# Projecting the first two groups of tokens without the modulation's shift, and adding its products to copied projections

## The chip, the cores and the metric

The kernel runs on the 8 cores of one Trainium2 chip. Each core takes one of the 8 batch entries (2048 tokens of 1024 channels), and the cores exchange nothing. The metric is the time in microseconds (us) of the slowest core for one execution. A core has TensorE (PE in the rows; PEld is its weight load), VectorE (DVE), ScalarE (ACT), GpSimd (POOL) and SyncE (SP). SP and POOL also issue DMAs; only POOL's DMAs convert float32 in memory to bf16 on chip.

## The reference, cut to what matters

```
mod = silu(c) @ w_ada + b_ada
shift_m, scale_m, gate_m, shift_f, scale_f, gate_f = split(mod, 6)
h = rms_norm(x, g_norm_mix) * (1.0 + scale_m) + shift_m
q_a, kv_a, k_rope, conv_in, gate_logits = split(h @ w_in)
q = rms_norm(q_a) @ w_q_up ;  k, v = rms_norm(kv_a) @ w_kv_up ; rotary on q and k parts
y_a = attention(q, k, v) @ w_attn_o
u, u_gate = split(conv_in)
z = u * sigmoid(u_gate)
y_b = silu(layer_norm(depthwise_conv(z, w_dw))) @ w_conv_out
x = x + gate_m * ((sigmoid(g_a) * y_a + sigmoid(g_b) * y_b) @ w_out)
x = x + gate_f * swiglu(rms_norm(x) * (1 + scale_f) + shift_f) ;  out = rms_norm(x)
```

## The kernel before, in words

Channels lie on the 128 partitions, in 8 chunks; tokens lie in the free dimension, in 4 groups (g = 0 to 3) of 512. A chunk of a group is one tile of 128x512.

**The front.** Everything up to attention is one list, `T.front`, that `front_order` writes by hand. Every engine walks the same list and takes from it what is its own, strictly in order; semaphores tie the engines together. The change is in this list and in the order of the DMAs. Its labels:
- `xs` (ACT squares a chunk of x), `xm` (PE sums the squares over channels, 8 matmuls for a group), `xr` (ACT makes the reciprocal root, an Ln and an Exp).
- `xn` (DVE: x times the root, 8 tiles to `hT`), `mods0` (PE: the products that give shift and scale, one column each; DVE adds the bias), `h` (times the gain with the scale, plus the shift: on DVE, for group 1 on ACT).
- `cu`, `ug` (PE: u and its gate, four chunks of each, 8 matmuls a chunk; `products` is one cu and one ug), `th` (ACT: tanh of ug), `glu` (DVE: z from th and cu); `gated` is th and glu, `pair` is products and gated.
- `kva`, `rmsk`, `rk`, `kvn` (PE product, PE sum of squares, ACT root, DVE scaling: the compressed key and value), `kr` and `rope` (rotary key), `qa`, `qs`, `qst`, `rq`, `qn` (the same for the query), `kn` and `v` (PE; ACT evicts kn in two halves, DVE evicts v), `dg` (DVE makes one of 16 diagonal weight tiles of the convolution).
- `sine`: ACT makes sines and cosines from angles that 9 DVE instructions on 64x1024 prepare, for each half.

PSUM has 8 banks, and `out` gives them to products in turn (`turn["n"] % 8`). A product waits until the bank's last user is evicted (`begin`).

**The loads.** SP loads x of group 0 (8 chunks) and the positions, waits for the third load of `w_ada` (`md2`), loads x of group 1, and later groups 2 and 3 (after `win4` and `win0`). POOL issues at once the four `w_ada` loads (`md0`, `md1` hold the shift, `md2`, `md3` the scale; four column chunks in each), waits until the third x chunk of group 1 has landed (`xl10`), and issues the nine `w_in` chunks (`win1`, `win5`, ... for cu and ug, `win0` for kva), then the smaller weights. The shuffles that put z into the convolution's layout follow on both queues.

The rest (attention over the groups, gates, output projection, SwiGLU) starts when the front is done and is not touched. The functions of the diff:

Of the kernel before, what the change touches and what calls it, by code (L numbers as in the profile page):

```python
# [18 lines left out]
GT = 512  # L19
# [123 lines left out]
def front_order(t):  # L143
# [120 lines left out]
    pair(1, 3)
    do("h", 2, range(8))
    do("dg", 0, (0,))
    kva(0)
    kva(1)
    rmsk(0)
# [12 lines left out]
    small("kn", 0, (0, 1))  # L282
# [4 lines left out]
    small("kn", 0, (2, 3))  # L287
# [18 lines left out]
    small("v", 1, (3,))  # L306
    kva(2)
# [260 lines left out]
def build_nc():  # L568
# [91 lines left out]
    ones = sb("ones", [128, 128], BF16)  # L660
    blk = sb("blk", [128, 128], BF16)
# [18 lines left out]
    def gcol(g):  # L680
# [6 lines left out]
                "caT", "consts", "zero", "rop", "csT", "gsT", "ghT",  # L687
# [5 lines left out]
    with contextlib.ExitStack() as stack:  # L693
# [15 lines left out]
        def shuffle(e, g, half, blocks, moved):  # L709

            for c in (2 * half, 2 * half + 1):
                b, n, _ = T.bank[("cu", g, c)]
                e.wait_ge(s["fr%d" % b], n)
            if g == 0:
                e.wait_ge(s["zero"], 4)
# [7 lines left out]
        def _(e):  # L723
# [10 lines left out]
            e.wait_ge(s["md2"], 16)  # L734
# [9 lines left out]
            for g in (2, 3):  # L744
                if g == 2:
                    e.wait_ge(s["win4"], 16)
                else:
                    e.wait_ge(s["win0"], 16)
# [3 lines left out]
            for a in (0, 2):  # L752
                for i in range(4):
                    shuffle(e, a + (i // 2 if a else i % 2), i % 2 if a else i // 2, (0, 1), "zsa")
# [28 lines left out]
        def _(e):  # L783
# [9 lines left out]
            for i in range(4):  # L793
                e.dma_start(out=kTm[:, 4 * i:4 * i + 4, :, :], in_=wada_d[4 * i:4 * i + 4].rearrange("j p k m -> p j k m")).then_inc(s["md%d" % i], 16)
            e.wait_ge(s["xl10"], 16)
            for i in (1, 5, 2, 6, 3, 7, 4, 8, 0):
                if i == 0:
                    e.wait_ge(s["xl3"], 32)
                e.dma_start(out=win9[:, i, :, :], in_=win_d[i]).then_inc(s["win%d" % i], 16)
            e.dma_start(out=wkr, in_=wkr_d).then_inc(s["wkr"], 16)  # L800
# [4 lines left out]
            e.wait_ge(s["xl13"], 32)  # L805
            e.dma_start(out=wcv, in_=wcv_d).then_inc(s["wcv"], 16)
            e.dma_start(out=wq, in_=wq_d).then_inc(s["wq"], 16)
            for a in (0, 2):
                for i in range(4):
                    shuffle(e, a + (i // 2 if a else i % 2), i % 2 if a else i // 2, (2, 3), "zsb")  # L810
# [38 lines left out]
        def _(e):  # L849
# [61 lines left out]
            for label in T.front:  # L911
# [15 lines left out]
                elif kind == "mods0":  # L927
                    b, _ = begin(("mods", 0))
                    for j in range(16):
                        if j % 4 == 0:  # L930
                            e.wait_ge(s["md%d" % (j // 4)], 16)
                        mod(j, b, kTm[:, j, :, :], j)
                elif kind in ("cu", "ug"):
# [4 lines left out]
                    for k in range(8):  # L938
                        if kind == "cu" and label[2] == 0 and k % 4 == 0:
# [3 lines left out]
                elif kind == "kva":  # L943
                    if g == 0:
                        e.wait_ge(s["win0"], 16)
                    lin(label, win9[:, 0, :, :], h(g))
# [65 lines left out]
            def PV_tiles(n):  # L1012
                e.wait_ge(s["exp"], n + 1)
# [104 lines left out]
        def _(e):  # L1118
# [33 lines left out]
            for label in T.front:  # L1152
# [451 lines left out]
```

## Time and profile before

| | |
|---|---|
| Median of 3 runs | 1157.25 us (1156.69 to 1158.59) |
| The profiled execution: its own time | 1157.64 us |
| Its span, first to last instruction, slowest core (core 4) | 1156.0 us (the cores: 1148.3 to 1156.0 us) |
| PE busy, DVE busy, ACT busy | 1079.2, 586.2, 531.5 us of the span |

The time is 1.6 us more than the span. An engine's busy share is the time in which it has an instruction running. Matmuls overlap, so a busy PE can still be a slow one; how many matmuls start in a stretch tells more. The times of the rows count from the span's start.

### The profile page before, as it was taken

How to read it: one execution, taken by the hardware profiler on the slowest of the kernel's cores; microseconds unless marked ns; L12 is line 12 of the kernel's file. 1: busy time of each engine (PE TensorE's matmuls, PEld its weight loads, DVE VectorE, ACT ScalarE, POOL GpSimd, SP SyncE). 2: the span in 40 equal slices, each digit the busy share in tenths (PEclk: the TensorE clock that was granted, in tenths of full speed). 3: DMA queues.
4: the chain of work that ended last, by engine and by line, in shares of the span. 5: the costliest groups of instructions: out<-in, count | busy, mean ns of one | idle time of the engine just before them, and what ended most of it. 6: DMA issues, size and time to landing. Idle time of an engine off the chain costs nothing.

```text
span 1156.0 us, 16863 instructions; the slowest of 8 cores (1148.3 to 1156.0 us)
## 1 busy us (share of the span) xinstructions
PE 1079.2 (93%) x5181; PEld 483.1 (42%) x5284; DVE 586.2 (51%) x723; ACT 531.5 (46%) x628; POOL 233.5 (20%) x379
## 2 busy tenths in 40 slices
PE   1599998999999999999899999999999899999994
PEld 0244443333444444444344444444444344444442
DVE  6438853688965666354643433113644644343114
ACT  2458675999999996222811111113222811111112
POOL 1117400000011012123411111242113321111322
PEclk9999999999999999999999999999999999999998
DMA  9995120000033444994464555347993454554324
GB/s 174 170 201 130 30 53 10 6 14 19 10 47 65 73 73 67 162 215 69 74 92 73 75 79 72 53 79 121 215 201 56 73 92 76 80 78 68 52 49 146
DMA packets 69315, 100.96 MB, mean 87 GB/s; under 512 B 20976, under 2 KB 28656, under 8 KB 69232
## 3 DMA queue, kind: packets, MB, share of 16 engines
q0 software_dynamic: 41024, 68.99, 38.9%
q1 hardware_dynamic: 27776, 30.10, 10.1%
q8 instruction: 49, 0.80, 0.3%
q10 hardware_dynamic: 432, 0.79, 0.2%
q14 instruction: 34, 0.28, 0.1%
HBM read 153.21 MB, written 8.39 MB: 140 GB/s over the span
## 4 chain that ended last, share of the span: by engine, by line
PE 89%; DMA 4%; ACT 3%; DVE 2%; issue 2%; POOL 0%; POOLq 0%; ACTq 0%; DVEq 0%; SPq 0%
PE psb L1099 25%; PE psb L873 21%; PE psb L1112 13%; PE psb L1005 9%; PE psb L1018 9%; PE psb L941 4%; DMA KV<-w_ada_c 3%; PE psb L985 3%; PE psb L906 1%; PE psb L1046 1%; DMA U<-x_t 1%; PE psb L920 1%; PE psb L952 1%; DVE U L1500 1%; PE psb L878 1%
## 5 line engine op out<-in xcount | busy, mean ns | idle before, releaser
L1144 ACT ACTIVATE tt<-psb 128x512 f32<-128x512 f32 x93 | 55.2, 597 | 193.1 <-PE psb L1099 110.6
L1005 PE MATMUL psb<-U,KV 128*128 128x512 bf16 x499 | 136.9, 381 | 7.5 <-ACT U L1210 4.1
L1099 PE MATMUL psb<-U,KV 128*128 128x512 bf16 x628 | 140.1, 381 | 0.7
L1485 DVE SCALAR_TENSOR_TENSOR U<-psb,small,U 128x512 f32<-128x512 f32 x64 | 48.0, 751 | 148.5 <-PE psb L1112 120.3
L1463 DVE RECIPROCAL tt<-psb 64x512 f32<-64x512 f32 x32 | 107.4, 3355 | 30.8 <-PE psb L1018 30.4
L1099 PE MATMUL psb<-U,wr 128*128 128x512 bf16 x420 | 95.2, 383 | 3.6 <-DVE tt L1505 3.0
L1099 PEld LDWEIGHTS psb<-U,KV 128*128 128x128 bf16 x640 | 63.0, 98 | 77.1 <-issue 2.7
L1210 ACT ACTIVATE U<-psb 128x1536 bf16<-128x1536 f32 x57 | 83.2, 1460 | 7.0 <-PE psb L1005 6.2
L1210 ACT ACTIVATE xha<-psb 128x1536 bf16<-128x1536 f32 x57 | 83.3, 1461 | 4.6 <-PE psb L1005 4.0
L1210 ACT ACTIVATE sqa<-psb 128x1536 bf16<-128x1536 f32 (+1 forms) x57 | 82.9, 1454 | 3.6 <-PE psb L1005 2.9
L1144 ACT ACTIVATE wq<-psb 128x512 f32<-128x512 f32 x50 | 29.8, 598 | 115.6 <-PE psb L1099 76.3
L1242 ACT ACTIVATE U<-U 128x512 bf16<-128x512 f32 x32 | 20.1, 629 | 132.9 <-DVE U L1485 132.9
L1112 PE MATMUL psb<-KV 128*128 128x512 bf16 x347 | 77.0, 379 | 0.3
L1005 PEld LDWEIGHTS psb<-U,KV 128*128 128x128 bf16 x512 | 44.5, 97 | 75.5 <-issue 39.6
L791 POOL DMA_DIRECT2D wr<-w_ada_c x32 | 17.1, 550 | 263.8 <-PE psb L906 133.2
L1505 DVE SCALAR_TENSOR_TENSOR tt<-tt,psb 128x512 f32<-128x512 f32 x45 | 30.9, 687 | 76.3 <-ACT tt L1144 76.3
L1099 PEld LDWEIGHTS psb<-U,wr 128*128 128x128 bf16 x432 | 42.4, 98 | 54.9 <-issue 4.6
L873 PE MATMUL psb<-hT,KV 128*128 128x512 bf16 x249 | 59.8, 379 | 0.3
L873 PE MATMUL psb<-hT,wr 128*128 128x512 bf16 x250 | 59.5, 379 | 0.5 <-issue 0.2
L941 PE MATMUL psb<-hT,U 128*128 128x512 bf16 x253 | 57.6, 381 | 0.2
L1099 PE MATMUL psb<-U,cs 128*128 128x512 bf16 x237 | 54.2, 383 | 3.2 <-DVE tt L1505 3.0
L873 PE MATMUL psb<-U,KV 128*128 128x512 bf16 x223 | 54.2, 379 | 0.2
(199 smaller groups left out, 1605.8 us busy)
## 6 DMA issues: line engine op xcount, KB each, us to landing
KV<-w_gu_c POOLq DMA_DIRECT2D x44, 256.0 KB, 4.8
U<-x_t SPq DMA_DIRECT2D x32, 256.0 KB, 7.3
wr<-w_ada_c POOLq DMA_DIRECT2D x32, 256.0 KB, 6.3
U<-x_t SPq DMA_DIRECT2D x16, 512.0 KB, 18.1
out<-U SPq DMA_DIRECT2D x29, 256.0 KB, 3.5
wr<-w_gu_c POOLq DMA_DIRECT2D x28, 256.0 KB, 5.0
KV<-w_ada_c POOLq DMA_DIRECT2D x4, 1024.0 KB, 30.0
KV<-w_gate_c POOLq DMA_DIRECT2D x16, 256.0 KB, 6.7
```

Source lines behind the costliest of these rows:

```text
L873: i = e.matmul(bank(b), w[:, k, :], rhs[k], start=(k == 0), stop=(k == nk - 1))
L941: m = e.matmul(bank(b), win9[:, i, k, :], hT[:, k, gcol(g)], start=(k == 0), stop=(k == 7))
L985: m = e.matmul(bank(b), dg[k][:, d * 128:(d + 1) * 128], zP[:, k, d:d + 512], start=(d == 0), stop=(d == 8))
L1005: m = e.matmul(bank(3 * (n % 2) + j - 3 * n), kT[:, hd, kt * 128:(kt + 1) * 128], qT[:, hd, :], start=True, stop=True)
L1018: e.matmul(bank(6 + H % 2), v_and_ones(kt, H % NH), pT[n % NPT][:, i * 512:(i + 1) * 512], start=(kt == 0), stop=(kt == 15)).then_inc(s["p ...
L1099: m = e.matmul(bank(b), w[:, k, :], m2T[:, k, hcol(g)], start=(k == 0), stop=(k == 7))
L1112: m = e.matmul(bank(b), w[:, k % 8, :], actT[:, k, hcol(g)], start=(k == 0), stop=(k == NFF - 1))
L1144: e.activation(out=tiles[i], in_=bank(T.bank[label][0]), func=AF.Tanh, scale=0.5).then_inc(s[sem], 1)
L1210: e.activation(out=pT[N % NPT][:, 0:w], in_=PSB[:, 1536 * (N % 2):1536 * (N % 2) + w], func=AF.Exp, scale=ATTN_SCALE).then_inc(s["exp"], 1)
L1463: e.reciprocal(out=rec[o, :], in_=bank(b)[dn, :]).then_inc(s["rc"], 1)
L1485: e.scalar_tensor_tensor(out=x1[:, c, hcol(g)], in0=bank(T.bank[label][0]), scalar=ghT[:, col:col + 1], in1=x1[:, c, hcol(g)], op0=ALU.mul ...
L1505: e.scalar_tensor_tensor(out=tp[i], in0=tp[i], scalar=1.0, in1=bank(T.bank[label][0]), op0=ALU.add, op1=ALU.mult).then_inc(done(label), 1)
```

## The change: what it does

1. `w_ada`'s scale columns (`md2`, `md3`) are loaded first, then the eight `w_in` chunks for cu and ug, and only then the shift columns (`md0`, `md1`), `win0` and the smaller weights. x of group 1 is loaded when `win1` has landed, x of group 2 when `md1` has, x of group 3 when `wkr` has.
2. For groups 0 and 1, `xn` makes x times root times gain with scale in one instruction, and cu and ug are projected from that, without the shift. ACT copies each of the 16 products to SBUF (`cp`), into the part of `KV` named `raw`.
3. When the shift is there (`shift`, 64 one-column products), 64 products of two columns give W times shift (`bias`; two columns, since the shift is split into two bf16 numbers). DVE adds the shift to `hT` of both groups (`h`), so that kva, kr, qa and the later gates see the full h. GpSimd adds the bias to the 8 copied cu tiles, tanh takes it for the 8 ug tiles as its own bias, and glu reads both from SBUF.
4. The list is written in another order around this: the eight `gated` of groups 0 and 1 come after kva, the statistics and the norm of group 2 after qa of group 0, kn of group 0 before cu of group 2. The angles and the sine of the second half come after group 0's norm; the ones of the value tile are written by GpSimd later.

```diff
     for c in range(8):
         xs(0, (c,))
         xm(0, (c,))
-        if c in (3, 6):
-            F.append(("sine", c // 4))
+    F.append(("sine", 0))
     xr(0)
-    do("xn", 0, range(8))
     t.use(("mods", 0), turn["n"] % 8)
     turn["n"] += 1
     F.append(("mods0",))
-    do("h", 0, range(8))
+    do("xn", 0, range(8))
+    F.append(("warm",))
+    products(0, 0)
+    products(0, 1)
+    do("cp", 0, (0,))
     xs(1, range(8))
+    F.append(("sine", 1))
+    products(0, 2)
+    do("cp", 0, (1, 2))
     xm(1, range(8))
     xr(1)
-    F.append(("warm",))
+    products(0, 3)
+    do("cp", 0, (3,))
     do("xn", 1, range(8))
+    F.append(("pads",))
+    for c in range(4):
+        products(1, c)
+        do("cp", 1, (c,))
+    t.use(("mods", "shift"), turn["n"] % 8)
+    turn["n"] += 1
+    F.append(("shift",))
+    do("h", 0, range(8))
+    out(("bias",))
     do("h", 1, range(8))
-    pair(0, 0)
...
-    do("dg", 0, (0,))
     kva(0)
     kva(1)
+    for c in range(4):
+        gated(0, c)
+    xs(2, range(8))
     rmsk(0)
     kr(0)
     rmsk(1)
     kr(1)
-    do("dg", 0, (1, 2, 3))
     qa(0, 0)
     qa(0, 1)
+    xm(2, range(8))
+    xr(2)
+    for c in range(8):
+        do("xn", 2, (c,))
+        do("h", 2, (c,))
+    qst(0)
+    small("kn", 0, range(4))
+    do("dg", 0, (0, 1))
     xs(3, range(8))
-    pair(2, 0, lambda: qst(0))
+    pair(2, 0)
+    gated(1, 0)
+    gated(1, 1)
+    do("dg", 0, (2, 3))
     pair(2, 1)
+    gated(1, 2)
+    gated(1, 3)
...
-            e.wait_ge(s["md2"], 16)
+            e.wait_ge(s["win1"], 16)
             for c in range(8):
                 e.dma_start(out=xs[1][:, c, :], in_=x_d[c, :, gcol(1)]).then_inc(s["xl%d" % (8 + c)], 16)
...
+            modulation(2)
+            e.wait_ge(s["xl3"], 16)
+            modulation(3)
+            for i in (1, 5, 2, 6, 3, 7, 4, 8):
                 e.dma_start(out=win9[:, i, :, :], in_=win_d[i]).then_inc(s["win%d" % i], 16)
+            modulation(0)
+            modulation(1)
...
+            for g in range(2):
+                for c in range(4):
+                    b, n = T.free(("cu", g, c))
+                    e.wait_ge(s[b], n)
+                    e.tensor_tensor(out=raw[g][2 * c], in0=raw[g][2 * c], in1=bass.AP(bs, 16 + c, [[24, 128], [0, GT]]), op=ALU.add).then_inc(s["ub"], 1)
...
+                elif kind == "cp":
+                    for i in range(2):
...
+                        e.activation(out=raw[g][2 * label[2] + i], in_=bank(b), func=AF.Identity).then_inc(s["fr%d" % b], 1)
+                elif kind == "th" and g < 2:
...
+                    e.activation(out=raw[g][2 * c + 1], in_=raw[g][2 * c + 1], func=AF.Tanh, scale=0.5, bias=bias[:, 4 + c:5 + c]).then_inc(s["tb"], 1)
```

Three places show how the change moves instructions on the two engines that stand between the loads and the products. Names are those of the tiles (`U` holds x, `rs` and here also `U` the roots, `KV` the raw copies, `sqa` squares).

On ACT, around the statistics of group 1. Before: its eight squares, the two steps of the root, the eight `h` of group 1, the first tanh.

```order
L1125 ACTIVATE hT<-U 128x512 x8
L1132 ACTIVATE U<-psb,small 128x512
L1137 ACTIVATE U<-U 128x512
L1168 ACTIVATE hT<-hT,small 128x512 x8
L1144 ACTIVATE tt<-psb 128x512 x5
```

The same place in the changed kernel (L1174 squares, L1199 sine, L1219 copies, L1181 and L1186 the root):

```order
L1186 ACTIVATE rs<-rs 128x512
L1219 ACTIVATE KV<-psb 128x512 x2
L1174 ACTIVATE hT<-U 128x512 x8
L1199 ACTIVATE cs<-U 64x1024
L1219 ACTIVATE KV<-psb 128x512 x4
L1181 ACTIVATE U<-psb,small 128x512
L1186 ACTIVATE U<-U 128x512
L1219 ACTIVATE KV<-psb 128x512 x10
```

The second sine and four copies now stand between group 1's squares and its root, and the eight `h` of group 1 have left ACT.

On ACT, from the squares of kva (`sqa`) on. Before (L1180 and L1182 are `rk`, the second `hT<-U` group is group 3's squares):

```order
L1125 ACTIVATE sqa<-psb 128x512 x2
L1180 ACTIVATE U<-psb,small 128x512
L1182 ACTIVATE U<-U 128x512
L1180 ACTIVATE U<-psb,small 128x512
L1182 ACTIVATE U<-U 128x512
L1125 ACTIVATE sqa<-psb 128x512 x2
L1125 ACTIVATE hT<-U 128x512 x8
```

The same place in the changed kernel (L1224 is tanh on a raw tile, L1235 and L1237 `rk`, the first L1181 and L1186 `xr` of group 2, the second `rq` of group 0, L1243 the first half of a kn eviction):

```order
L1174 ACTIVATE sqa<-psb 128x512 x2
L1224 ACTIVATE KV<-KV,bs 128x512 x4
L1174 ACTIVATE hT<-U 128x512 x8
L1235 ACTIVATE U<-psb,small 128x512
L1237 ACTIVATE U<-U 128x512
L1235 ACTIVATE U<-psb,small 128x512
L1237 ACTIVATE U<-U 128x512
L1174 ACTIVATE sqa<-psb 128x512 x2
L1181 ACTIVATE rs<-psb,small 128x512
L1186 ACTIVATE rs<-rs 128x512
L1181 ACTIVATE rs<-psb,small 128x512
L1186 ACTIVATE rs<-rs 128x512
```

Four tanh and the eight squares of group 2 now stand ahead of `rk`, and group 2's root behind it; the `hT<-U` row is group 2's here.

On DVE, what stands around the norm of group 2. Before (L1348 `xn`, L1366 `glu`, L1355 `h`, L1408 `dg`, L1383 `kvn`):

```order
L1348 TENSOR_TENSOR hT<-U,rs 128x512 x4
L1366 SCALAR_TENSOR_TENSOR U<-tt,psb 128x512
L1348 TENSOR_TENSOR hT<-U,rs 128x512 x4
L1366 SCALAR_TENSOR_TENSOR U<-tt,psb 128x512
L1355 TENSOR_SCALAR hT<-hT,small 128x512 x8
L1408 TENSOR_TENSOR U<-U 128x1152
L1383 SCALAR_TENSOR_TENSOR wr<-psb,small,U 128x512
```

The same in the changed kernel (L1434 adds the shift to group 1, L1446 `glu`, L1474 `kvn`, L1465 to L1469 `rope`, L1408 and L1439 the first `xn` and `h` of group 2, of eight such pairs):

```order
L1434 TENSOR_SCALAR hT<-hT,small 128x512 x8
L1446 SCALAR_TENSOR_TENSOR U<-KV 128x512 x4
L1474 SCALAR_TENSOR_TENSOR wr<-psb,small,U 128x512
L1465 TENSOR_TENSOR U<-psb,cs 32x512
L1466 TENSOR_TENSOR U<-psb,cs 32x512
L1469 TENSOR_TENSOR KV<-U 32x512
L1474 SCALAR_TENSOR_TENSOR wr<-psb,small,U 128x512
L1465 TENSOR_TENSOR U<-psb,cs 32x512
L1466 TENSOR_TENSOR U<-psb,cs 32x512
L1469 TENSOR_TENSOR KV<-U 32x512
L1408 TENSOR_TENSOR hT<-U,rs 128x512
L1439 TENSOR_SCALAR hT<-hT,small 128x512
```

Group 2's norm stood ahead of `kvn` and `rope`; now it stands behind both of them.

## Rows read from the trace of the kernel before

**Rows 1.** The profile page: the span.

```profile
span 1156.0 us, 16863 instructions; the slowest of 8 cores (1148.3 to 1156.0 us)
```

**Rows 2.** DMA issues of the first 140 us: line, count, size of one, us to landing.

```profile
U<-x_t SPq DMA_DIRECT2D x32, 256.0 KB, 7.3
KV<-w_ada_c POOLq DMA_DIRECT2D x4, 1024.0 KB, 30.0
U<-w_in_c POOLq DMA_DIRECT2D x9, 256.0 KB, 9.7
```

**Rows 3.** Stretches: length, busy us (instructions) by engine, granted clock, DMA share, GB/s.

```profile
0.00:51.00 51.00, 11.18 (x141) 5.16 (x142) 29.20 (x48) 15.63 (x23) 6.14 (x13) 1.00 0.92 177
37.60:46.60 9.00, 0.99 (x32) 0.93 (x32) 4.91 (x8) 0.53 (x2) 0.00 (x0) 1.00 0.96 224
99.00:195.10 96.10, 93.10 (x419) 40.95 (x426) 66.22 (x91) 66.11 (x105) 27.09 (x51) 1.00 0.23 46
226.40:230.40 4.00, 3.97 (x11) 1.54 (x12) 0.68 (x1) 2.72 (x3) 0.00 (x0) 0.57 0.13 26
```

**Rows 4.** PE in order of time: start, length, work, idle before and its releaser.

```profile
34.83 1.89 PE L878 MATMUL psb<-small,KV 128*128 128x1 bf16 x64
...
46.64 0.99 PE L878 MATMUL psb<-small,KV 128*128 128x1 bf16 x32 [8.03 <-DMA KV<-w_ada_c]
...
52.15 2.76 PE L926 MATMUL psb<-ones 128*128 128x128 bf16 x24
54.94 21.41 PE L941 MATMUL psb<-hT,U 128*128 128x512 bf16 x94
...
85.06 3.62 PE L873 MATMUL psb<-hT,U 128*128 128x512 bf16 x16
...
96.31 1.89 PE L941 MATMUL psb<-hT,U 128*128 128x512 bf16 x8
...
117.95 1.89 PE L941 MATMUL psb<-hT,U 128*128 128x512 bf16 x8
...
195.07 1.46 PE L1005 MATMUL psb<-U,KV 128*128 128x512 bf16 x6
```

**Rows 5.** ACT in order of time.

```profile
23.80 1.05 ACT L1150 ACTIVATE cs<-U 64x1024 bf16<-64x1024 f32 x1
...
33.68 0.63 ACT L1125 ACTIVATE hT<-U 128x512 bf16<-128x512 f32 x1 [1.71 <-DMA U<-x_t]
35.12 1.28 ACT L1132 ACT_TABLE_LOAD   x1 [0.81 <-PE psb L920]
...
37.20 0.63 ACT L1137 ACTIVATE rs<-rs 128x512 f32<-128x512 f32 x1
...
94.55 0.69 ACT L1180 ACTIVATE U<-psb,small 128x512 f32<-128x512 f32 x1 [2.45 <-DVE wr L1383]
...
97.06 4.25 ACT L1125 ACTIVATE hT<-U 128x512 bf16<-128x512 f32 x8
...
125.52 0.59 ACT L1187 ACTIVATE KV<-psb 64x512 bf16<-64x512 f32 x1
```

**Rows 6.** The page: the costliest group of ACT, with its mean in ns.

```profile
L1144 ACT ACTIVATE tt<-psb 128x512 f32<-128x512 f32 x93 | 55.2, 597 | 193.1 <-PE psb L1099 110.6
```

**Rows 7.** DVE in order of time.

```profile
37.93 4.91 DVE L1348 TENSOR_TENSOR hT<-U,rs 128x512 bf16<-128x512 f32 x8 [5.62 <-ACT rs L1137]
...
48.36 2.67 DVE L1355 TENSOR_SCALAR hT<-hT,small 128x512 bf16<-128x512 bf16 x8 [0.18 <-DVE small L1267]
...
93.70 0.75 DVE L1383 SCALAR_TENSOR_TENSOR wr<-psb,small,U 128x512 bf16<-128x512 f32 x1
...
99.73 3.90 DVE L1408 TENSOR_TENSOR U<-U 128x1152 bf16<-128x1152 bf16 x3
...
104.99 1.27 DVE L1366 SCALAR_TENSOR_TENSOR U<-tt,psb 128x512 bf16<-128x512 f32 x2
...
108.42 4.91 DVE L1348 TENSOR_TENSOR hT<-U,wr 128x512 bf16<-128x512 f32 x8 [0.89 <-ACT wr L1137]
```

More of the change, by code:

```diff
@@ L187, in gated @@
     def gated(g, c):
+        if g < 2:
+            t.mark(("zg", g, c), "zg")
+            do("th", g, (c,))
+            do("glu", g, (c,))
+            return
         n = t.ring("t", ("ug", g, c), NT)
@@ L660, in build_nc @@
     ones = sb("ones", [128, 128], BF16)
+    raw = [[KVf[:, 4096 * (g + 1) + i * GT:4096 * (g + 1) + (i + 1) * GT] for i in range(8)] for g in range(2)]
+    sh2 = sb("sh2", [128, 16], BF16)[:, :].rearrange("p (k n) -> p k n", n=2)
+    bs = sb("bs", [128, 24], F32)
+    bias = bs[:, 16:24]
     blk = sb("blk", [128, 128], BF16)
@@ L745, in _ @@
                 if g == 2:
-                    e.wait_ge(s["win4"], 16)
+                    e.wait_ge(s["md1"], 16)
                 else:
-                    e.wait_ge(s["win0"], 16)
+                    e.wait_ge(s["wkr"], 16)
                 for c in range(8):
@@ L926, in _ @@
                         e.matmul(bank(b)[:, 0:128], ones[:, :], ones[:, :], start=True, stop=True)
-                elif kind == "mods0":
-                    b, _ = begin(("mods", 0))
-                    for j in range(16):
+                elif kind in ("mods0", "shift"):
+                    b, _ = begin(("mods", 0 if kind == "mods0" else "shift"))
+                    for j in range(8):
                         if j % 4 == 0:
-                            e.wait_ge(s["md%d" % (j // 4)], 16)
-                        mod(j, b, kTm[:, j, :, :], j)
+                            e.wait_ge(s["md%d" % (j // 4 + (2 if kind == "mods0" else 0))], 16)
+                        mod(j, b, kTm[:, j + (8 if kind == "mods0" else 0), :, :], j)
+                elif kind == "bias":
+                    b, full = begin(label)
+                    e.wait_ge(s["sh2"], 2)
+                    for i in range(8):
+                        for k in range(8):
+                            m = e.matmul(bank(b)[:, 2 * i:2 * i + 2], win9[:, i + 1, k, :], sh2[:, k, :], start=(k == 0), stop=(k == 7))
+                    m.then_inc(full, 1)
                 elif kind in ("cu", "ug"):
@@ L1303, in _, with rope_in @@
             e.memset(cs[0:64, :], 1.0).then_inc(s["zero"], 1)
-            e.memset(bass.AP(KV, VA + 64, [[KVW, 128], [192, 64], [1, 64]]), 1.0).then_inc(s["zero"], 1)
-            e.wait_ge(s["pos"], 32)
-            for half in range(2):
+            def rope_in(half):
                 n = 9 * half
@@ L1356, in _ @@
                                     op0=ALU.mult, op1=ALU.add).then_inc(s["hw"], 1)
+                elif kind == "glu" and g < 2:
+                    c = label[2]
+                    n = T.at[("zg", g, c)][1]
+                    e.wait_ge(s["tb"], n)
+                    e.wait_ge(s["ub"], n)
+                    e.scalar_tensor_tensor(out=zst[g][:, c, :], in0=raw[g][2 * c + 1], scalar=1.0, in1=raw[g][2 * c], op0=ALU.add,
+                                           op1=ALU.mult).then_inc(s["zg"], 1)
                 elif kind == "glu":
```

111 lines of the change are left out of this document (66 added, 45 removed).

## The prediction

> **What bounds the kernel now.** I read the span first, then the stretches, then PE's order of time, and then who keeps PE waiting. From 99 to 195.1 us PE is busy for 93.1 of 96.1 us, 419 matmuls [rows 3], and attention starts at 195.07 [rows 4]. The change ends before that point, so what matters is by how much it moves that start: whatever PE is late (or early) at a point of the front, from which the same dense work follows, is the change in the time. Ahead of 55 us PE waits for loads. It has the first 64 columns of the modulation's products at 34.83, the last 32 at 46.64 after 8.03 us of waiting for `w_ada`, and starts the first real product at 54.94, after the 24 warming matmuls [rows 4]. In those 51 us the DMA engines are 0.92 busy and move 177 GB/s [rows 3]. From 54.94 on PE hardly pauses: kva at 85.06, cu of group 2 at 96.31, cu of group 3 at 117.95 [rows 4].
>
> **The change, step by step.** I follow the clock from the span's start to two points with the same work behind them before and after: the start of cu of group 2, and the start of cu of group 3. A PE matmul counts 0.22 us: 136 matmuls between 54.94 and 85.06 [rows 4].
>
> *Loads.* Before the first product the changed kernel needs x of group 0, positions, `md2`, `md3`: 8, 2 and 2 times 256, 256 and 1024 KB [rows 2] (the positions' two loads have x's chunk size), 4.7 MB, at 177 GB/s [rows 3] 27 us. POOL holds `md3` back until a chunk of x has landed; I add 2 us for that. So the scale is there at 29, `win1` near 31, and PE can project group 0 from about 31 on, paced by `w_in` loads and DVE, which lies wholly in time that PE idled before. That is the gain: 64 matmuls, 14 us, leave the path.
>
> x of group 1 is asked for when `win1` lands, at 31. It then has `w_in` and, behind it, `md0` in the POOL queue beside it. Before, from 37.6 to 46.6, two such streams moved 224 GB/s together [rows 3], of which `md3` alone is 1.05 MB, so about half each. At 112 GB/s 2.1 MB take 19 us; with 2 us until the first bytes it has landed at **52**. With the engines to itself (all of 224) it would be at 43, at half of 177 GB/s at 57. The Trainium skill (DMA: Bandwidth & Descriptors, Issuing engines are not separate DMA queues) says that DMAs of all engines run on the same 16 DMA engines and interleave; by it the landing is that of the shared stream, and without the sharing the sum below would be 9 us less. The trace agrees with the sharing.
>
> *From the landing to group 1's products.* ACT's list has between group 1's squares and its root the second sine and four copies. The last square takes 0.63; the sine 1.05 [rows 5], and since Ln and Exp ran between the sines now, a table load of 1.28 before it and one more after it [rows 5]; four copies at 0.6 [rows 6]; the table load, Ln and Exp from 35.12 to 37.83, 2.7 us [rows 5]. With the hand-over that is 8.2: `xn` of group 1 starts at 60.2 (before, the root of group 1 needed no load, and no sine or copy stood ahead of it). Eight `xn` 4.9 [rows 7], cu ends 0.4 later at 65.5, seven chunks more, 56 matmuls, 12.4 us: 77.9. PE has idled or been paced by DVE until then. Behind a pause of PE a stretch of attention shows a lower granted clock, 11 matmuls in 4.0 us at 0.57, most of it at 1.2 instead of 2.4 GHz [rows 3], where 2.4 us would do. I add 1.6: **79.5**.
>
> *The shift.* Its columns are long there (all loads up to `md1` are 11.0 MB, at 177 GB/s 62 us), so PE goes on: 64 columns 1.9 us [rows 4]. DVE needs 0.7 from PE's last column to its first `h` (46.64 plus 0.99 to 48.36 [rows 4, 7]), here with one small instruction more 0.85; `h` of group 0 2.7 [rows 7]; meanwhile PE makes the 64 bias products, hidden, cost 1.9 if that cover were gone. Then DVE makes the bias (three small ones, 0.85) and only then `h` of group 1, 2.7; kva of group 1 is queued behind that and takes 1.9. K, the end of kva of group 1, is at 79.5 + 1.9 + 0.85 + 2.7 + 0.85 + 2.7 + 1.9 = **90.4**. Before it was 85.06 + 3.62 = 88.7 [rows 4]. So the head start is spent when the front gets here, and glu of both groups and the norm of group 2 are still to be done.
>
> *From K to cu of group 2.* This is the term that decides. ACT in order: square of kva 0.7 with hand-over, table load and four tanh 1.3 + 2.4, eight squares of group 2 4.25, table load with Ln and Exp for `rk` 2.7 [rows 5, 6]: K + 11.4. DVE's kvn, rope, kvn, rope took from 93.70 to 99.73 [rows 7], 6.0: K + 17.4. ACT has group 2's root by then (a second `rk`, two squares, `xr`: K + 16.1). Then eight pairs of `xn` and `h`, of which each `h` waits for its own `xn` to finish: 0.7 + 0.1 + 0.33, eight times 1.12 or 9.0: K + 26.4. `rq` of group 0 writes the same tile `rs` that `xn` reads, so it waits for the eighth `xn` at K + 25.9; its Ln and Exp take 1.4 [rows 5], DVE's first `qn` 0.7, and cu of group 2 needs the PSUM bank that this `qn` frees: K + 28.2, at 118.6. PE had 10 us of work since K (rmsk, kr, qa, and after two short waits for `kvn`'s banks the sums of group 2). Before, cu of group 2 started at 96.31; qst and four kn (1.3 us) are ahead of it now, so it compares with 97.6. PE is **21.0** late here.
>
> *To cu of group 3.* ACT now has, behind `rq`, eight half evictions of kn at 0.6 [rows 5] and the squares of group 3 (4.25) before it comes to tanh of group 2: K + 36.5, with a table load and the tanh K + 38.4. DVE waits for it and then has glu three times (0.6 each), two dg (1.3 each [rows 7]), three glu, one dg ahead of `xn` of group 3: it starts at K + 46.0. `xn` takes 4.9, one glu, `h` 2.7, and the eviction of the value product whose bank cu of group 3 needs 0.6: K + 55, or 145.4. PE is queued from qa of group 1 on, which waits for the bank of glu behind the eight `xn`. Before, cu of group 3 started at 117.95 [rows 4]. PE is **27.4** late; 6.4 of it are made here.
>
> *Costed at nothing.* The 16 copies but four lie beside products. GpSimd's eight adds follow the bias at about 86 and the first glu is at K + 2.6, behind four tanh; even at 2 us each the first four are done before K + 4.4. The `ones` on GpSimd and the shuffles are needed from 175 on. Queued behind the adds on POOL are the convolution's weights and shuffles, first needed 30 us later. If the adds took over 2 us each, `kvn` would be late by four times the excess.
>
> **Sum.** 1157.6 (the profiled execution, 0.4 over the median; span 1156.0 [rows 1]) + 27.4 = 1185; against the median 1157.25 + 27.4 = 1184.7. I forecast **1184**.
>
> **Rivals.** *Faster: the head start is kept.* 64 matmuls leave the path (14.1 us), 64 shift columns move onto it and 64 bias products are added (3.8): 1157.25 - 10.3 = 1147. For it: PE's idle time before 54.94 is real, and nothing but order keeps ACT and DVE from being ready. Against it: it needs cu of group 2 at PE's own pace, K + 10, where ACT and DVE have 28 us of work in one chain; and cu of group 3 would have to start before 117.95, for which the same chains would have to be 27 us shorter. From a landing of x of group 1 at 25 us it would decide, and by 25 us not even group 0's loads are through. 0.05.
>
> *No change.* The same with half of both chains absorbed because the engines overlap where I have them one after another: 1157, within the 0.2% that a measurement of this kernel can tell. It needs the same end from two sides. 0.03.
>
> *Slower, but by 10 to 17 us.* x of group 1 lands at 43 to 47, no clock is lost (1.6), and the backlog before group 3 (6.4) is partly absorbed by ACT: 1157.25 + 27.4 - 9 - 1.6 - 2 = 1172; with the landing alone 1176. For it: x's loads took 7.3 us from issue to landing at the median [rows 2], where I have 21 for the last of the eight. 0.14.
>
> *Slower by more: table loads cost more than their rows.* On the chain the change adds four table loads (before the second sine, before group 1's root, before the tanh of group 0, before `rk` behind it or the tanh of group 2). In the rows the load ends at 36.40 and Exp, behind an Ln, starts at 37.20 [rows 5]: an Ln of 0.69, as at 94.55, just fills that, and nothing is left for a drain. If each load also drained the engine for as long as it lasts, the sum would be 4 x 1.3 = 5.2 more, 1190. The Trainium skill (ScalarE: Activation LUTs, What ACT_TABLE_LOAD costs) gives a drain of about 1.4 us to each switch, and the same page asks to batch calls by table set, which this list undoes. The trace disagrees with the drain here. 0.05.
>
> *The forecast*, 1176 to 1192: 0.73.
>
> **How the numbers follow.** The range reaches from 1171 (most of the smaller case) to 1192 (x at 57, 5 more, and part of the drain): about 0.83. Slower by over 0.2%: 0.73 + 0.14 + 0.05 = 0.92; same 0.03; faster 0.05.
>
> **What would show it.** Right: PE's first product of 512 columns near 31 to 36 us, with pauses; x of group 1 landed near 52; a sine with a table load between group 1's squares and its root; kva near 85 to 90; PE idle for over 10 us ahead of cu of group 2, released by DVE, at about 118; a second stall ahead of qa of group 1 and cu of group 3; attention starting near 222. Wrong: attention starting before 195 would mean that the chain from K is not serial as I have it; a landing at 43 with K at 81 would make it the smaller case; adds of GpSimd far above 2 us, or shuffles that come late for the convolution, would make it slower than the range.

## The result, and the profile after

The changed kernel takes **1208.66 us** (median of 5 runs) against 1157.25 before: a ratio of 1.0445, 95% interval 1.0432 to 1.0458, 51.4 us slower. The forecast was 1184, range 1171 to 1192: the sign was right, half of the loss was missed, and the time lies outside the range. Of some kernels single runs had a die at a lower clock; they are left out of the ratios and of every time from here on, which makes the changed kernel 1208.52 (1208.29 to 1209.07).

The span and the clock over it, from the page of the slowest core (core 2):

```profile
span 1207.1 us, 17156 instructions; the slowest of 8 cores (1197.7 to 1207.1 us)
...
PEclk9877789999999999999999999999999999999998
```

The DMA issues of the first 140 us, beside [rows 2] (size, median us to landing). A chunk of `w_in` now takes twice as long:

```profile
U<-x_t SPq DMA_DIRECT2D x32, 256.0 KB, 9.4
KV<-w_ada_c POOLq DMA_DIRECT2D x4, 1024.0 KB, 26.8
U<-w_in_c POOLq DMA_DIRECT2D x9, 256.0 KB, 19.8
```

PE in order of time, core 2, beside [rows 4]. Two of the rows of before with the same work are cu of group 2, at 96.31, and cu of group 3, at 117.95; here they are at 137.63 and 166.64:

```profile
32.12 0.99 PE L914 MATMUL psb<-small,KV 128*128 128x1 bf16 x32 [7.32 <-DMA KV<-w_ada_c]
...
35.49 1.61 PE L986 MATMUL psb<-hT,U 128*128 128x512 bf16 x4
...
64.57 0.58 PE L956 MATMUL psb<-hT,ones 128*128 128x512 bf16 x1 [3.33 <-ACT hT L1174]
64.95 6.21 PE L986 MATMUL psb<-hT,U 128*128 128x512 bf16 x16
...
73.94 17.33 PE L986 MATMUL psb<-hT,U 128*128 128x512 bf16 x62 [0.28 <-DVE hT L1405]
91.11 1.75 PE L914 MATMUL psb<-small,KV 128*128 128x1 bf16 x64
...
96.03 3.57 PE L909 MATMUL psb<-hT,U 128*128 128x512 bf16 x8 [0.37 <-DVE hT L1434]
105.17 3.57 PE L909 MATMUL psb<-hT,U 128*128 128x512 bf16 x8 [5.57 <-DVE hT L1434]
...
137.63 9.15 PE L986 MATMUL psb<-hT,U 128*128 128x512 bf16 x32 [11.46 <-DVE qan L1486]
...
160.71 6.10 PE L909 MATMUL psb<-hT,wr 128*128 128x512 bf16 x16 [4.43 <-DVE U L1457]
166.64 1.89 PE L986 MATMUL psb<-hT,U 128*128 128x512 bf16 x8
...
187.86 1.89 PE L909 MATMUL psb<-hT,U 128*128 128x512 bf16 x8 [2.25 <-DVE KV L1478]
...
247.01 1.46 PE L1052 MATMUL psb<-U,KV 128*128 128x512 bf16 x6
```

Attention starts at 247.01 instead of 195.07 [rows 4], 51.9 later, and the time is 51.4 more: all of the loss is made ahead of attention, as in the forecast. Who makes it is read from the engines that PE waits for. ACT first, from the first to the last square of group 1's x and on to its root:

```profile
43.00 0.63 ACT L1174 ACTIVATE hT<-U 128x512 bf16<-128x512 f32 x1 [0.82 <-DMA U<-x_t]
...
59.88 0.63 ACT L1174 ACTIVATE hT<-U 128x512 bf16<-128x512 f32 x1 [3.09 <-DMA U<-x_t]
63.80 0.63 ACT L1174 ACTIVATE hT<-U 128x512 bf16<-128x512 f32 x1 [3.29 <-DMA U<-x_t]
64.44 1.28 ACT L1199 ACT_TABLE_LOAD   x1
65.74 1.05 ACT L1199 ACTIVATE cs<-U 64x1024 bf16<-64x1024 f32 x1
66.82 2.07 ACT L1219 ACTIVATE KV<-psb 128x512 f32<-128x512 f32 x4
68.90 1.28 ACT L1181 ACT_TABLE_LOAD   x1
70.20 0.69 ACT L1181 ACTIVATE U<-psb,small 128x512 f32<-128x512 f32 x1
```

Every square waits for its chunk; the last has landed at 63.8, 30.5 us after SP began to issue the eight loads at 33.3. The cores differ here: on cores 1, 3, 4 and 7 the loads are issued from 29.5 to 30.6 and the last square starts at 57.3 to 58.2, on cores 0, 2, 5 and 6 from 33.3 to 33.6 and at 62.8 to 64.4. The time is that of the later cores. Then `xn` of group 1 and `h` of groups 0 and 1 on DVE, and beside the last of them GpSimd's eight additions:

```profile
71.72 5.39 DVE L1405 SCALAR_TENSOR_TENSOR hT<-U,small 128x512 bf16<-128x512 f32 x8 [24.12 <-ACT U L1186]
...
93.59 2.19 DVE L1434 TENSOR_SCALAR hT<-hT,small 128x512 bf16<-128x512 bf16 x8
...
96.39 8.53 DVE L1434 TENSOR_SCALAR hT<-hT,small 128x512 bf16<-128x512 bf16 x8
```

```profile
96.42 8.35 POOL L839 TENSOR_TENSOR KV<-KV,bs 128x512 f32<-128x512 f32 x8 [66.18 <-DVE bs L1429]
```

The same eight instructions take 2.19 us for group 0 and 8.53 for group 1, where each takes about as long as one addition, 1.04 us. The stretches, in the columns of [rows 3] (the clock stands ahead of the DMA share and GB/s):

```profile
33.30:43.00 9.70, 8.41 (x47) 4.57 (x45) 8.96 (x15) 1.20 (x3) 0.00 (x0) 1.00 1.08 161
43.00:50.50 7.50, 6.03 (x28) 2.55 (x26) 4.16 (x5) 2.21 (x4) 0.00 (x0) 1.00 1.06 220
50.50:63.80 13.30, 2.13 (x4) 0.41 (x4) 0.00 (x0) 2.20 (x5) 0.00 (x0) 0.60 1.01 170
...
71.70:91.10 19.40, 17.53 (x64) 6.75 (x65) 5.54 (x10) 5.06 (x9) 0.00 (x0) 0.82 0.74 230
96.00:105.00 9.00, 3.57 (x8) 1.02 (x8) 8.77 (x10) 0.60 (x1) 8.58 (x9) 0.50 0.00 0
```

While x of group 1 lands, the engines move 161, 220 and 170 GB/s, 5.5 MB in 30.5 us; x is 2.1 MB of them. The granted clock is .60 while PE idles, .82 in group 1's products, and .50, all of it at 1.2 GHz, around kva.

### The profile page after: what moved, and what is told of

Same layout as the page of the kernel before. It is cut to its first block, busy times and chain, and to the rows that moved or that the text cites. A ratio compares the mean times of both kernels' runs of the same rounds, so it can differ in the third digit from the quotient of the medians.

```text
span 1207.1 us, 17156 instructions; the slowest of 8 cores (1197.7 to 1207.1 us)
## 1 busy us (share of the span) xinstructions
PE 1104.0 (91%) x5348; PEld 487.8 (40%) x5348; DVE 592.4 (49%) x736; ACT 535.1 (44%) x636; POOL 246.0 (20%) x388
## 4 chain that ended last, share of the span: by engine, by line
PE 80%; ACT 5%; DVE 5%; DMA 4%; issue 3%; SPq 1%; POOLq 0%; POOL 0%; ACTq 0%; DVEq 0%
PE psb L1148 23%; PE psb L909 20%; PE psb L1161 12%; PE psb L1052 9%; PE psb L1067 8%; DMA U<-x_t 3%; PE psb L1032 3%; PE psb L986 2%; PE psb L942 1%; DMA U<-w_in_c 1%; DVE hT L1434 1%; DVE U L1497 1%; ACT U L1287 1%; ACT hT L1174 1%; PE psb L914 1%
## 5 line engine op out<-in xcount | busy, mean ns | idle before, releaser
L1193 ACT ACTIVATE tt<-psb 128x512 f32<-128x512 f32 x85 | 50.5, 597 | 184.1 <-PE psb L1148 119.2
L1552 DVE RECIPROCAL tt<-psb 64x512 f32<-64x512 f32 x32 | 107.4, 3355 | 30.6 <-PE psb L1067 30.3
L986 PE MATMUL psb<-hT,U 128*128 128x512 bf16 x256 | 66.7, 413 | 15.2 <-DVE qan L1486 11.5
L909 PE MATMUL psb<-hT,wr 128*128 128x512 bf16 x256 | 62.5, 391 | 4.4 <-DVE U L1457 4.4
## 6 DMA issues: line engine op xcount, KB each, us to landing
KV<-w_ada_c POOLq DMA_DIRECT2D x4, 1024.0 KB, 26.8
```

The costliest lines, as they stand in the source:

```text
L909: i = e.matmul(bank(b), w[:, k, :], rhs[k], start=(k == 0), stop=(k == nk - 1))
L986: m = e.matmul(bank(b), win9[:, i, k, :], hT[:, k, gcol(g)], start=(k == 0), stop=(k == 7))
L1193: e.activation(out=tiles[i], in_=bank(T.bank[label][0]), func=AF.Tanh, scale=0.5).then_inc(s[sem], 1)
L1552: e.reciprocal(out=rec[o, :], in_=bank(b)[dn, :]).then_inc(s["rc"], 1)
```

## The experiments

My theory after the result: four places make the loss, one behind the other, so each can be undone by itself. (1) x of group 1 lands late because the converting loads behind it in POOL's queue share the engines. (2) `h` of group 1 is slowed by the additions. (3) The sine with its table loads stands between squares and root. (4) From K (the end of kva of group 1) to cu of group 2, and on to group 3, one chain of ACT and DVE work sets the pace. The rivals stand in each expectation. In the kernels `bias`, `hw` and `xl15` are semaphores: of the bias, of the `h` made, and of the last x chunk of group 1.

**The additions behind `h` of group 1.**

```diff
             e.wait_ge(s["bias"], 1)
+            e.wait_ge(s["hw"], 16)
             for g in range(2):
```

> Changed kernel, but GpSimd's eight bias adds wait until VectorE has added the shift to both groups. Theory A (the adds and VectorE's bf16 additions hold each other up): group 1's eight additions take 2.2 to 2.7 us instead of 8.5, kva of group 1 ends about 5.5 us earlier after the shift, the kernel is 4 to 6 us faster than the changed one (near 1203). Rival (those additions are slow for another reason, such as PE reading the same tile): they stay at 8.5 us and the time at 1208.

1202.66 us, ratio 1.0393 (1.0375 to 1.0411), 5.9 less. `h` of group 1, then `glu` of group 0, which now has the additions beside its first half, from 105.56 to 107.69 (core 4):

```profile
96.81 2.19 DVE L1435 TENSOR_SCALAR hT<-hT,small 128x512 bf16<-128x512 bf16 x8
...
105.56 3.87 DVE L1447 SCALAR_TENSOR_TENSOR U<-KV 128x512 bf16<-128x512 f32 x4 [6.56 <-ACT KV L1225]
```

8.53 became 2.19, and of the 6.3 us 5.9 reached the end. The rival had those eight at 8.5 whatever the additions do; the additions are the cause.

**The shift's loads behind x of group 1.**

```diff
+            e.wait_ge(s["xl15"], 16)
             modulation(0)
             modulation(1)
```

> Changed kernel, but the loads of the shift's columns wait until x of group 1 has landed. Theory B (x of group 1 is late because converting loads that stand behind w_in keep taking the DMA engines): x of group 1 lands at 54 to 57 instead of 64 on the profiled core, the projection of group 1 starts 7 us earlier and the kernel is 5 to 8 us faster than the changed one, unless the shift, now later, becomes the wait (it lands near 73 and is needed near 84). Rival (its own queue or memory is the limit): it still lands near 64.

1197.96 us, ratio 1.0353 (1.0333 to 1.0374), 10.6 less, more than the 5 to 8 expected. The last five squares run without a wait between them (core 4):

```profile
50.12 3.19 ACT L1175 ACTIVATE hT<-U 128x512 bf16<-128x512 f32 x5 [1.68 <-DMA U<-x_t]
```

They end at 53.3 instead of 64.4. (The wait also holds back what stands behind the shift in POOL's queue: `win0` and the smaller weights.) The landing is set by what is in the queues beside it, and not by x's own queue.

**The sines ahead of group 1's squares.**

```diff
         xm(0, (c,))
-    F.append(("sine", 0))
+        if c == 3:
+            F.append(("sine", 0))
+    F.append(("sine", 1))
     xr(0)
...
     xs(1, range(8))
-    F.append(("sine", 1))
```

> Changed kernel, but both halves' angles and sines stand ahead of group 0's root, as far as they go before the scale has landed at 32. Theory C (sine and its table load stand on the path from the landing of x of group 1 to its norm): from the last square of group 1 to its norm 4.3 us instead of 7.9, kernel 3.6 us faster (near 1205). Rival (something behind it absorbs it): the root is earlier, the time stays.

1203.25 us, ratio 1.0398 (1.0377 to 1.0418), 5.3 less, where 3.6 was expected. From the last square to `xn` it takes 4.0 us (64.18 to 68.16) instead of 7.9, and the clock is back sooner: on core 0 it is 1.00 from 71.7 to 86.0, and 57 matmuls take 12.46 us. In the changed kernel 62 took 17.33; the first five of these were still paced by `xn`, 0.66 us apart, which leaves 14.0 for 57.

```profile
73.69 12.46 PE L987 MATMUL psb<-hT,U 128*128 128x512 bf16 x57 [0.29 <-DVE hT L1406]
```

So 3.9 us were the two table loads and the sine, and about 1.5 came from PE's clock.

**Group 0's gated work behind `xn` and `h` of group 2.**

```diff
     kva(1)
-    for c in range(4):
-        gated(0, c)
     xs(2, range(8))
...
         do("h", 2, (c,))
+    for c in range(4):
+        gated(0, c)
     qst(0)
```

> Changed kernel, but tanh and glu of group 0 stand behind the norm of group 2. Theory D (ScalarE's list from kva to group 2's root sets the start of group 2's projection): from the end of kva to that start 25 us instead of 28.9, kernel 3 to 4 us faster (near 1205). Rival (VectorE's list or the bank of the query product sets it): the interval stays at 29.

1205.79 us, ratio 1.0421 (1.04 to 1.0441), 2.7 less, where 3 to 4 was expected. K is at 108.35, cu of group 2 (core 5) 24.8 behind it instead of 28.9:

```profile
133.14 9.84 PE L986 MATMUL psb<-hT,U 128*128 128x512 bf16 x32 [12.70 <-DVE qan L1486]
```

**Spare matmuls while x lands.**

```diff
+                    if g == 1 and c >= 3:
+                        spare = begin(("cu", 0, 3))[0]
+                        for _ in range(10):
+                            e.matmul(bank(spare), ones[:, :], win9[:, 1, 0:4, :], start=True, stop=True)
                     need(T.at[("sq", ("xs", g, c))])
                     m = e.matmul(bank(b), ones
```

(The expectation counts six chunks with the fourth; the edit has the last five, 50 matmuls.)

> The changed kernel with 60 more multiplications of 512 columns that nobody reads, ten ahead of each of group 1's last five chunk sums and of chunk 3's, so that TensorE works while x of group 1 lands. Clock theory (the low clock of group 1's products comes from TensorE's idling during the landing): x still lands at 63 to 64 us, the granted clock of the 62 products is near 1.00 instead of .82, they take about 13 us instead of 17.3, and the time is 3 to 4 us lower, about 1205 us. Rival: the clock is set by something else, the products stay at 17 us, and the time is 1208 to 1211 us.

1209.19 us, ratio 1.0446 (1.0426 to 1.0467): no change. The clock while x lands is 1.00 instead of .60, but that of the products behind it is as low as before (core 2):

```profile
43.00:63.00 20.00, 17.66 (x79) 7.63 (x79) 0.66 (x1) 7.91 (x12) 0.00 (x0) 1.00 1.07 198
63.00:71.00 8.00, 3.33 (x7) 0.67 (x7) 4.90 (x8) 3.83 (x6) 0.00 (x0) 0.78 1.07 189
71.00:92.00 21.00, 19.16 (x189) 10.21 (x192) 5.15 (x19) 4.78 (x8) 1.46 (x2) 0.83 0.51 169
```

The theory in this form fell. What is left is the pause right ahead of the products, 4.20 us behind group 0's last chunk, which the spare work does not fill and the moved sine shortens. But with the three edits below no such pause is left (0.23 us on core 0), and there the loss is back on cores 0 and 5 (57 matmuls in 14.14 and 14.15 us) and not on core 2 (56 in 12.46). Which pauses cost is not settled.

**x of group 1 asked for as early as before.**

```diff
-            e.wait_ge(s["win1"], 16)
+            e.wait_ge(s["md2"], 16)
             for c in range(8):
                 e.dma_start(out=xs[1][:, c, :]
```

> The changed kernel with the load of x of group 1 released by the landing of the second 512 columns of the scale's weights, as before the change, and not by w_in's third third. Sharing theory (the landing of x of group 1 is set by how much of the DMA's rate it gets beside the converting loads): x of group 1 lands at about 50 to 55 us, the scale's or `h`'s weights land 3 to 6 us later and stall group 0, and the time falls by 4 to 9 us, 1200 to 1205 us. Rival: what x gains the loads for group 0 lose in full, group 0's products move by 8 us or more, and the time is 1207 to 1215 us.

(`md2` is the scale's first 512 columns, `win1` the first `w_in` chunk that lands.) 1199.48 us, ratio 1.0367 (1.0349 to 1.0385), 9.0 less. All of x of group 1 is there when ACT comes to it: its eight squares run from 49.09 to 53.34 in one piece. The scale's columns come 7.0 later, at 39.14, and the price is paid by group 0 alone, which still ends ahead of group 1 (core 5):

```profile
39.14 0.99 PE L914 MATMUL psb<-small,KV 128*128 128x1 bf16 x32 [13.64 <-DMA KV<-w_ada_c]
...
95.84 3.38 PE L909 MATMUL psb<-hT,U 128*128 128x512 bf16 x8 [5.54 <-DVE hT L1434]
```

**The first three edits together.** Additions behind `h`, shift loads behind x, sines early.

> Three edits at once: GpSimd's eight additions behind `h` of group 1, the first loads of the shift's weights behind x of group 1's landing, and the sines ahead of group 1's copies. All work is computed. Additivity theory: the stalls lie one behind the other, so their gains of 6.0, 10.0 and 5.3 us add: 1208.7 - 21.3 = about 1187 us, attention's start at about 226 us. Rival: the clock's part of the sine edit (1.4 us beyond its table loads) was given by the wait that the held loads remove as well, or the held loads make the shift or w_in's first third late for group 1: 1190 us or more, with a new idle stretch of TensorE ahead of the shift's products.

1186.24 us, ratio 1.025 (1.0229 to 1.027), 22.3 less: the sum of the parts is 21.8. That the two agree so closely is in part luck: on the slowest core the clock's 1.5 us are lost again, and x lands 0.9 earlier than with its loads held alone. On core 5 K is at 80.21 + 6.27 = 86.5, 2.2 *ahead* of before (88.7 [rows 4]), and cu of group 2 is 28.7 behind K, as in the unmended kernel:

```profile
80.21 6.27 PE L912 MATMUL psb<-hT,U 128*128 128x512 bf16 x16 [0.41 <-DVE hT L1437]
...
115.22 9.29 PE L989 MATMUL psb<-hT,U 128*128 128x512 bf16 x32 [11.31 <-DVE qan L1489]
```

So the 29.0 us that are left against before are made wholly behind K.

**Those three, and the section behind K reordered.**

```diff
     kva(1)
-    for c in range(4):
-        gated(0, c)
     xs(2, range(8))
     rmsk(0)
     kr(0)
+    xm(2, range(8))
+    xr(2)
     rmsk(1)
     kr(1)
+    do("xn", 2, range(8))
+    do("h", 2, range(8))
     qa(0, 0)
     qa(0, 1)
-    xm(2, range(8))
...
+    for c in range(4):
+        gated(0, c)
     qst(0)
```

> The kernel of three edits with the section behind group 1 reordered: the statistics and `xn` and `h` of group 2 ahead of q of group 1 and of group 0's gated work. All work is computed. Order theory (from K of group 1 to the conv of group 2 the path is group 2's statistics, `xr`, `xn` and `h`, lengthened by the gated work and q that stand between them): the stretch is 20 to 22 us instead of 28.9, and the time is about 7 us under the kernel of three edits, about 1180 us. Rival: the gated work and q are only pushed behind, and delay the conv of group 2 or the convolution's inputs of group 3 by as much: the time is within 2 us of the kernel of three edits.

1196.64 us, ratio 1.0341 (1.032 to 1.0361): 10 *more* than the three edits alone, which neither the theory nor the rival has. But six of its cores have spans up to 1178.9, 5.8 under the longest of the three edits (1184.7), and two have 1195.1 and 1193.4. Those two ran at a clock of .81 from 137 to 300 us with PE busy for 156.9 of 163 us (core 6):

```profile
137.00:300.00 163.00, 156.90 (x593) 63.09 (x591) 93.05 (x97) 112.80 (x126) 16.17 (x25) 0.81 0.11 20
```

In each of the four runs two or four cores have spans of 1192.4 to 1196.4, at a mean clock of .955 to .962, where the others have .976 or more. On core 0, an undisturbed one, cu of group 2 starts 18.6 behind K instead of 28.7, but the stretch from there to cu of group 3 is 33.0 instead of 29.2. So the time of this version does not measure the order; the 5.8 us between its undisturbed cores and the three edits do. Why this list meets the low clock where the others do not is open.

**Group 2 prepared ahead.** The three edits; x of group 2 is loaded right behind x of group 1, and its statistics, `xn` and `h` stand ahead of the key and value norms. The smaller weights wait for the last chunk of group 2's x, and the squares and root of group 3, the gated work of group 1, kn and `dg` are moved too; the diff shows the main moves.

```diff
+    xs(2, range(8))
     t.use(("mods", "shift"), turn["n"] % 8)
...
     do("h", 1, range(8))
+    xm(2, range(8))
+    xr(2)
     kva(0)
     kva(1)
+    do("xn", 2, range(8))
+    do("h", 2, range(8))
     rmsk(0)
...
     qa(0, 1)
+    products(2, 0)
+    for c in range(4):
+        gated(0, c)
+    xs(3, range(8))
+    products(2, 1)
+    qst(0)
```

> The kernel of three edits, and group 2 prepared ahead: its x is loaded right behind x of group 1 (the loads behind w_in's first third wait for it), its squares follow group 1's copies, its root follows `h` of group 1, its `xn` and `h` come ahead of the key and value norms, and group 0's gated work, q and kn stand behind the first conv products of group 2. All work is computed. Order theory (what is left of the loss, 29 us, lies wholly between K of group 1 and the convolution's inputs of group 3, because ACT's and DVE's work that lay beside the products before now follows K): cu of group 2 starts 8 to 14 us behind K instead of 28.7, about 95 to 102 us, and the time is 1155 to 1168 us. Rival: the backlog is only moved (group 2's x lands at 80 us and delays K, or ACT and DVE hold PE before group 3 for as much): 1175 us or more.

1179.43 us, ratio 1.0184 (1.0162 to 1.0206), 6.8 under the three edits. The stretch behind K is 12.0 us, as the order theory has it; the time lies in the rival's range: cu of group 2 gained 14.7 us and cu of group 3 6.2. The backlog was in good part moved on. And `xn` of group 2 met the additions (core 1):

```profile
86.70 10.29 DVE L1413 TENSOR_TENSOR hT<-U,rs 128x512 bf16<-128x512 f32 x8 [1.78 <-ACT rs L1191]
```

**The additions behind `h` of group 2.** The wait on `hw` is for 24 instead of 16.

> The kernel with group 2 prepared ahead, and GpSimd's eight additions now wait for all of `h` of group 2 instead of group 1. All work is computed. Contention theory (DVE's instructions on SBUF run slower while GpSimd adds in SBUF, fp32 `xn` too: it took 10.3 us for eight beside the additions, 4.9 without): `xn` of group 2 takes 4.9 us, cu of group 2 starts 5 us earlier, `glu` of group 0 begins later by what is left of the additions, and the time falls by 3 to 6 us, to 1175 to 1178 us. Rival: `xn` of group 2 was slow for another reason (the loads that land meanwhile), it stays near 10 us, and the time stays at 1181 us.

1178.13 us, ratio 1.0175 (1.0153 to 1.0197), 1.3 less (the fastest run before this edit was 1179.07, the slowest with it 1178.70): the contention is shown, the 3 to 6 us expected of it are not. Cu of group 2 starts 4.8 earlier, cu of group 3 only 2.6. `xn` is back at 4.91; now the rotary keys meet the additions (core 1):

```profile
85.98 4.91 DVE L1413 TENSOR_TENSOR hT<-U,rs 128x512 bf16<-128x512 f32 x8 [2.18 <-ACT rs L1191]
...
94.88 0.70 DVE L1471 TENSOR_TENSOR U<-psb,cs 32x512 f32<-32x512 f32 x1
95.68 1.58 DVE L1474 TENSOR_TENSOR KV<-U 32x512 bf16<-32x512 f32 x1
```

The instruction with an input in PSUM keeps its 0.70, the one with both in SBUF goes from 0.68 to 1.58.

**Tanh of group 0 in ACT's gap.**

```diff
     kr(0)
+    do("th", 0, range(4))
     rmsk(1)
...
     products(2, 0)
+    qst(0)
+    xs(3, range(8))
     for c in range(4):
-        gated(0, c)
-    xs(3, range(8))
+        t.mark(("zg", 0, c), "zg")
+        do("glu", 0, (c,))
     products(2, 1)
-    qst(0)
```

> As the kernel with the additions behind `h` of group 2, and the tanh of group 0 goes into ACT's idle time between the two key and value norms; the norm of q stands ahead of group 3's squares, and `glu` of group 0 behind them. All work is computed. List theory (between cu of group 2 and cu of group 3 ACT's list sets the pace, with 2.6 us of table loads and 2.6 us of tanh in it that can lie in a gap of 9.9 us): another 3 to 6 us fall, to about 1171 us. Rival: DVE, full from the shift on, sets the pace there, and the time is within 1.5 us of the kernel without this edit.

1177.47 us, ratio 1.0169 (1.0153 to 1.0185): 0.7 less, within the rival's bound of 1.5, and too little to tell from nothing. At `glu` of group 2 DVE is not what holds it, though: it waits 5.84 us for a DMA (core 5):

```profile
111.41 1.28 DVE L1464 SCALAR_TENSOR_TENSOR U<-tt,psb 128x512 bf16<-128x512 f32 x2 [5.84 <-DMA U<-U]
```

That DMA is the shuffle that empties the tile of group 0's z for group 2's. Group 0's z is made at 103.1 to 105.6, behind the additions, which end at 102.2, and the norm of q. What this wait costs at the end no run shows.

The path in us (the slowest core of one execution of each, for the reordered section core 0; the time is the median over runs, so it can differ from this execution's by up to 1.7):

```
                        last      K      cu g2   cu g3   attention  time
                        square
before                   -       88.7    96.3   118.0    195.1   1157.25
changed                 63.8    108.7   137.6   166.6    247.0   1208.52
additions later         63.9    102.7   131.5   160.6    240.9   1202.66
shift loads held        52.7     97.7   126.6   155.9    236.4   1197.96
sines early             64.2    103.6   132.5   161.3    241.7   1203.25
gated work later        63.0    108.4   133.1   161.3    243.3   1205.79
x of group 1 early      52.8     99.2   128.2   157.5    238.0   1199.48
three edits             51.8     86.5   115.2   144.4    224.8   1186.24
and section reordered    -       86.2   104.8   137.8    220.0   1196.64
group 2 ahead            -       88.5   100.5   138.2    219.8   1179.43
additions behind it      -       88.1    95.7   135.6    217.3   1178.13
tanh in the gap          -       87.4    95.0   134.0    215.5   1177.47
```

No version beats the kernel before. The best has cu of group 2 at 95.0, 1.3 ahead of before, and loses 16.0 by cu of group 3. What sets the pace there is only in part shown.

## Why the prediction was wrong

The side and the chain behind K were right. Two steps of the sum failed. The first is the landing of x of group 1, 11.8 us late, where the share and the rate that x gets were mis-sized. The second is the way from the products to K, 6.7 us longer, where GpSimd's additions were costed at nothing.

*Loads to the scale.* Predicted 29, PE has the scale's last columns at 32.12 and the first product at 35.49, inside 31 to 36. x of group 1 was issued from 33.3 on, 2.3 behind the forecast's 31. The sum had 2 us more until the first bytes, so it counted x's transfer from 33: counted like that, the later issue cost 0.3.

*Landing, forecast 52, measured 63.8: 11.8 missed.* I gave x half of 224 GB/s. It got 2.1 MB in 30.5 us, 69 GB/s. There are two errors: the engines moved 179 GB/s on the mean (half of it would land x at 33.3 + 23.4 = 56.7, so 4.7 of the miss), and x had 38% of it, not half (7.1). The bound of 57 was not wide enough, since it still took half; four of the eight cores kept near it (57.3 to 58.2), but the slowest sets the time. With the shift's loads and those behind them held, x has landed by 52.7, at 108 GB/s: that is the rate I had given it, and it takes the wait to get it.

*From the last square to `xn`, forecast 8.2: measured 7.9.* The working was right, and moving the sine took 3.9 of it away. The rival with a drain at every table load did not come: the load starts at 64.44, 0.01 behind the square, and the sine 0.02 behind its end; the same at 68.90 and 70.20. The Trainium skill (ScalarE: Activation LUTs, What ACT_TABLE_LOAD costs) gives each switch a drain; no such time shows in these rows.

*From `xn` to the end of the products, forecast 19.3: measured 19.4*, with 1.6 for the clock as estimated (14.0 us for 57 matmuls against 12.46). That the estimate fits is luck in part, since it came from one stretch of attention and what brings the low clock is open. That it came from waiting for x was an idea of mine after the result, and the spare matmuls refuted it.

*From there to K, forecast 10.9: measured 17.6.* `h` of group 1 took 8.53 instead of 2.7 (5.8), and kva ran at 1.2 GHz behind the wait, 3.8 with its start instead of 1.9 (1.9); small ones gave 1.0 back. I had asked of the additions only whether `glu` would have to wait for their results, not whether they slow what runs beside them. Three experiments moved the slowness with the additions: off `h` and onto `glu`, onto `xn`, and off `xn` onto the rotary keys. The Trainium skill (SBUF — State Buffer, Who interferes with whom) has this as a rule: VectorE and GpSimd share a port pair that one instruction holds to its end, against VectorE's fast modes, and against VectorE instructions with two inputs in SBUF. The traces agree in each of the four kinds listed at the end (an `h` from 0.27 to 1.07 us, for one), and in that an instruction with an input in PSUM keeps its 0.70.

*K to cu of group 2, forecast 28.2: measured 28.9. On to cu of group 3, forecast 26.8: measured 29.0*, of which 2.5 is qa of group 1 at a clock of .58 (16 matmuls in 6.10 us, where 3.62 would do [rows 4]). The chain was right as written, which the three edits show: with K ahead of before, the loss of 29 stands. The edits of the order show what the stretch to cu of group 2 is made of: 4 for the gated work, 10 with `xr` and q too, 17 with group 2's squares and norms ahead. Of 10.4 us gained at cu of group 2 the reordered section keeps 6.6 at cu of group 3, and the kernel with group 2 ahead 6.2 of 14.7: more than half of what the latter takes out ahead of cu of group 2 comes back ahead of cu of group 3.

*Behind cu of group 3, forecast nothing: 3.2.* PE waits 0.68 and 2.25 before kva of groups 2 and 3, the second for DVE's eviction of v; before, that kva ran without a wait.

The misses add up: 11.8 - 0.2 + 6.7 + 0.7 + 2.2 + 3.2 = 24.4, and 27.4 + 24.4 = 51.8, where attention is 51.9 late.

## What to carry to other kernels

A head start on one engine is worth what the slowest chain behind it leaves: ask first what the moved work (here z, the norm of group 2, a buffer that must be emptied) was hidden beside, and whether anything is left to hide it. Before costing GpSimd work at nothing, look at what VectorE does in SBUF in the same microseconds, not only at who needs the result. And when a load is moved, list all loads that are issued before it lands: its rate is its share of them, and a single wait on the queue of the others (10.6 us here) can be worth more than the arithmetic.

## What the runs showed of the hardware

- GpSimd's fp32 addition of 128x512 (1.04 us) beside VectorE: a bf16 `tensor_scalar` goes from 0.27 to 1.07 us; an fp32 `tensor_tensor` with both inputs in SBUF from 0.61 to 1.29; four fp32 `scalar_tensor_tensor` from 2.52 to 3.87, with the additions beside the first 2.1 us only; a 32x512 `tensor_tensor` with both inputs in SBUF from 0.68 to 1.58; one with an input in PSUM stays at 0.70.
- x by SP's plain loads beside POOL's converting ones: 69 GB/s on the slowest core with all of them in the queue; with the shift's and those behind it held, 108 GB/s, landed by 52.7. Released earlier (19.3 instead of 33.3), they cost the other queue 7.0 us and gained 9.0 in the end.
- PE's granted clock fell to 1.2 GHz behind some pauses of PE and not behind others. In the changed kernel it is .60 while PE waits for x (2.13 us busy of 13.30), back at 1.00 from 84, and costs group 1's products about 1.5 us (14.0 for 57 matmuls against 12.46). With the spare matmuls it was 1.00 up to 63 us and then .78 and .83, with a pause of 4.20 us from 62.8 to 67.0; with the sines early it was 1.00 from 71.7. A short kva behind a wait ran wholly at 1.2 GHz: 3.57 us for 8 matmuls, 1.89 otherwise.
- In one kernel two cores ran at .81 for 160 us with PE 96% busy, while the other six stayed at .97 or more.
